# A router that works on raw rows, and a first expert pass without its empty combination

**Profiler page.** How to read it: one execution, slowest core, us unless ns; L and a number is a source line. 1 busy time by engine, 2 the same in 40 slices (tenths; PEclk the granted TensorE clock), 3 DMA queues, 4 the chain that set the end, 5 groups by cost and what they waited for, 6 DMA issues and landing times.

```text
span 1470.2 us, 18735 instructions
## 1 busy us (share of the span) xinstructions
PE 1429.7 (97%) x7652; PEld 1232.1 (84%) x7653; DVE 1189.6 (81%) x935; ACT 941.6 (64%) x729; POOL 141.9 (10%) x168
## 2 busy tenths in 40 slices
PE   7899999999979999999999999999999999999997
PEld 7898999988977888888888888888888888888885
DVE  3776655545986798899899899889989989988996
ACT  4534444434754677777777777767777767777774
POOL 0320453000950000000000000000000000000000
PEclk9999999999999999999999999999999999999999
DMA  6834676565355599999999999999999999999993
GB/s 223 266 130 160 209 251 238 184 197 177 116 189 184 203 359 373 379 354 370 339 355 371 375 366 360 360 351 357 370 371 350 365 352 364 346 376 385 360 358 139
DMA packets 206200, 438.60 MB, mean 298 GB/s; under 512 B 8561, under 2 KB 53745, under 8 KB 205345
## 3 DMA queue, kind: packets, MB, share of 16 engines
q1 hardware_dynamic: 203328, 427.95, 81.4%
q0 software_dynamic: 2784, 9.44, 1.7%
HBM read 430.02 MB, written 7.34 MB: 297 GB/s over the span
## 4 chain that ended last, share of the span: by engine, by line
PE 90%; DVE 3%; POOL 2%; SPq 2%; issue 2%; ACT 1%; DMA 0%; POOLq 0%; DVEq 0%; ACTq 0%
PE ps L1290 28%; PE ps L1292 28%; PE ps L1291 28%; POOL work L561 2%; PE ps L1627 2%; PE ps L1364 1%; DVE w_lo L341 1%; PE ps L1556 1%; PE ps L1557 1%; PE ps L1348 1%; SPq L361 1%; PE ps L1570 0%; PE ps L1571 0%; SPq L414 0%; ACT xs L701 0%
## 5 line engine op out<-in xcount | busy, mean ns | idle before, releaser
L341 DVE TENSOR_TENSOR w_lo<-raw,w_hi 128x2048 fp32r<-128x2048 f32 x399 | 921.8, 2313 | 176.6 <-ACT w_hi L336 174.5
L336 ACT ACTIVATE w_hi<-raw 128x2048 fp32r<-128x2048 f32 x399 | 763.9, 1916 | 255.0 <-PE ps L1292 238.3
L1290 PE MATMUL ps<-w_hi,xT_hi 128*128 128x512 f32 (+1 forms) x960 | 373.5, 389 | 1.4 <-DVE xT_lo L1174 1.4
L1292 PE MATMUL ps<-w_hi,xT_lo 128*128 128x512 f32 (+1 forms) x960 | 367.8, 383 | 0.0
L1291 PE MATMUL ps<-w_lo,xT_hi 128*128 128x512 f32 (+1 forms) x960 | 367.0, 382 | 0.0
L1290 PE MATMUL ps<-w_hi,act_hi 128*128 128x512 f32 x600 | 235.2, 392 | 4.9 <-DVE act_lo L1110 3.7
L1291 PE MATMUL ps<-w_lo,act_hi 128*128 128x512 f32 x600 | 234.3, 391 | 0.0
L1292 PE MATMUL ps<-w_hi,act_lo 128*128 128x512 f32 x600 | 234.3, 390 | 0.0
L1290 PEld LDWEIGHTS ps<-w_hi,xT_hi 128*128 128x128 f32 x960 | 180.5, 188 | 36.8 <-DVE w_lo L341 2.3
L1292 PEld LDWEIGHTS ps<-w_hi,xT_lo 128*128 128x128 f32 x960 | 180.4, 188 | 36.1
L1291 PEld LDWEIGHTS ps<-w_lo,xT_hi 128*128 128x128 f32 x960 | 180.7, 188 | 33.4
(11 more groups left out here) (219 smaller groups left out, 945.9 us busy)
## 6 DMA issues: line engine op xcount, KB each, us to landing
raw<-in_od_moe_w SPq DMA_DIRECT2D x336, 1024.0 KB, 6.6
raw<-in_ev_ffn_w SPq DMA_DIRECT2D x33, 1024.0 KB, 5.3
raw<-in_ev_w_in SPq DMA_DIRECT2D x14, 1024.0 KB, 10.1
raw<-in_od_w_pw SPq DMA_DIRECT2D x12, 1024.0 KB, 5.2
conv_mats<-mat_ring POOLq DMA_DIRECT2D x24, 256.0 KB, 4.8
raw<-conv_mats SPq DMA_DIRECT2D x6, 1024.0 KB, 4.8
raw<-in_ev_w_out SPq DMA_DIRECT2D x4, 1024.0 KB, 4.7
h<-in_x SPq DMA_DIRECT2D x2, 512.0 KB, 3.9
```

Of the source, the lines that this page charges most:

```text
L336: act.activation(hi_unit(k), raw[:, k % RAW, :], ACT.Copy).then_inc(hi_done, 1)
L341: dve.tensor_tensor(lo_unit(k), raw[:, k % RAW, :], hi_unit(k).bitcast(F32), ALU.subtract).then_inc(lo_done, 1)
L1290: pe.matmul(into, a_hi, b_hi, start=start, stop=False)
L1292: return pe.matmul(into, a_lo, b_hi, start=False, stop=stop)
```

**Timings so far.**

| what | value |
|---|---|
| time, median of 3 runs | 1471.72 us (1471.4 to 1472.3) |
| profiled execution: time, span | 1472.03 us, 1470.2 us |
| TensorE matmul busy | 1429.7 us, 97% |
| VectorE busy | 1189.6 us, 81% |
| ScalarE busy | 941.6 us, 64% |
| GpSimd busy | 141.9 us, 10% |
| chain that ended last | TensorE 90%, VectorE 3%, GpSimd 2%, ScalarE 1% |
| DMA, mean over the span | 298 GB/s |

**Reference program.**

```python
h = h + conformer_conv(...)
x = rmsnorm(h, od_norm_ffn)          # x * rsqrt(mean(x*x) + 1e-6) * weight
logits = x @ w_router                # (256, 8)
top_val, top_idx = lax.top_k(logits, 2)
gates = jax.nn.softmax(top_val, axis=-1)
for e in range(8):                   # dense_gate is zero but at the two chosen experts
    out = out + dense_gate[:, e:e + 1] * ((silu(x @ w1[e]) * (x @ w3[e])) @ w2[e])
h = h + out
return rmsnorm(h, final_norm)
```

**Patch.** The rows go to the router without their norm: the raw rows of the residual stream are turned, each token tile as soon as its residual is added, and the logits are computed by token tile, with tokens on the partitions, so that they need no turning back. The norm's weight is multiplied into the router's weights once, early in the kernel; the norm's per-token factor doesn't change the order of a token's logits and is multiplied only into the difference of the top two. The parts of the rows that the gather multiplies are made from the raw rows with the per-token factor, and the norm's weight is applied to the gathered columns, channel by channel, by ScalarE and VectorE (two instructions for each gathered pair of channels where there was one). The exponential and the gates move into pass 0. Pass 0 starts its first units while the last gathered channels are still being copied, and has no rounding of a previous result and no combination. The division of one unit of weights moves behind the counting of tokens, and nine products without use ahead of the transposes go while others are placed later.

```diff
+        def gathered_channel(xg, c, pair):
+
+            return xg[:, 256 * c:256 * c + (256 if pair else SLOTS)]
+
+        def gather_out(n, c, pair):
+
+            bank = ps[:, c // (2 if pair else 4) if n == 0 else 5, :]
+            return bank[:, 256 * (c % 2):256 * (c % 2 + 1)] if pair else bank[:, P * (c % 4):P * (c % 4 + 1)]
+
+        def gather_channels(r, pair):
+
+            return range(2 * r, 2 * r + 2) if pair else range(4 * r, 4 * r + 4)
...
-                    for r, v in ((V_BDW, od_b_dw), (V_LNG, od_ln_g), (V_LNB, od_ln_b)):
+                    for r, v in ((V_BDW, od_b_dw), (V_LNG, od_ln_g), (V_LNB, od_ln_b), (V_GAIN, od_norm_ffn)):
...
+            load_row(final_norm.unsqueeze(0))
             pool.wait_ge(ln_ready, 2)
             norm(3)
-            pool.wait_ge(xs_ready, 16)
-            load_row(final_norm.unsqueeze(0))
+            pool.wait_ge(xs_rest, TT)
+            pool.wait_ge(gates_ready, 1)
             norm(4)
...
-            squares(3)
-            for j in range(4):
-                act.wait_ge(turned, 12 + j + 1)
-                act.activation(xTf[:, 2 * j:2 * j + 2, :], ps[:, j, :].rearrange("p (c t) -> p c t", c=2),
-                               ACT.Copy).then_inc(xh_done, 1)
             for t in range(TT):
-                act.activation(xs_hi[:, t, :], xs[:, t, :], ACT.Copy).then_inc(xs_split, 1)
-            act.wait_ge(logits_done, 1)
-            act.activation(lgT[:, :], ps[0:E, 4, 0:T], ACT.Copy).then_inc(lgT_done, 1)
-            act.wait_ge(gd_ready, 1)
-            act.activation(ge[:, :], gd[:, :], ACT.Exp).then_inc(ge_done, 1)
+                act.wait_ge(res_added, 8 + 2 * (t + 1))
+                act.activation(xs[:, t, :], h[:, t, :], ACT.Square, accum_out=ss[:, t:t + 1]).then_inc(sq_done, 1)
+                if t == 0:
+                    for half in range(2):
+                        act.wait_ge(turned, 12 + half + 1)
+                        act.activation(hT[:, 0, 4 * half:4 * (half + 1), :],
+                                       ps[:, half, :].rearrange("p (c n) -> p c n", c=4), ACT.Copy).then_inc(hT_first, 1)
+            for t in range(TT):
+                act.wait_ge(rstd_ready, 6 + t + 1)
+                act.activation(xs_hi[:, t, :], h[:, t, :], ACT.Copy, scale=rstd[:, t:t + 1]).then_inc(xs_split, 1)
 
             def gather_hi(n, r, base, pair=True):
 
                 act.wait_ge(gathered, base + r + 1)
-                act.activation(gathered_part(xT_hi, r, pair), gather_bank(n, r, pair), ACT.Copy).then_inc(gath_hi, 1)
+                for c in gather_channels(r, pair):
+                    ins = act.activation(gathered_channel(xT_hi, c, pair), gather_out(n, c, pair), ACT.Copy,
+                                         scale=vecT[:, c, V_GAIN:V_GAIN + 1])
+                ins.then_inc(gath_hi, 1)
...
-                y_round(p)
+                if own_gather or p:
+                    y_round(p)
...
+                    if not own_gather and p == 0 and k == 1:
+                        act.wait_ge(gd_ready, 1)
+                        act.activation(ge[:, :], gd[:, :], ACT.Exp).then_inc(ge_done, 1)
...
+                    dve.wait_ge(router_in, 16)
+                    dve.tensor_tensor(router[:, :, :], router[:, :, :],
+                                      vecT[:, :, V_GAIN:V_GAIN + 1].to_broadcast([P, KD, E]),
+                                      ALU.mult).then_inc(router_scaled, 1)
                     dve.wait_ge(taps_turned, 1)
                     dve.tensor_copy(pair_taps[:, :, :], ps[:, 6, 0:HALVES * TAP_ROWS].rearrange("p (q r) -> p q r", q=HALVES)).then_inc(taps_ready, 1)
...
-            norm_rows(3)
-
-            dve.memset(ps[:, 6:8, :], 0.0).then_inc(moe_ready, 1)
-
-            dve.memset(gate_slot[:, :], 0.0).then_inc(comb_added, 1)
+            for half in range(2):
+                dve.wait_ge(turned, 12 + 2 + half + 1)
+                dve.tensor_copy(hT[:, 1, 4 * half:4 * (half + 1), :],
+                                ps[:, 2 + half, :].rearrange("p (c n) -> p c n", c=4)).then_inc(hT_second, 1)
             dve.memset(gate[:, :, E:E + 1], 0.0).then_inc(mul_done, 1)
             dve.memset(rank[:, :, E:E + 1], -1.0).then_inc(al_done, 1)
-            dve.memset(selT[:, :].bitcast(F32), 0.0).then_inc(selT_done, 1)
-            tick(DENSE - 1)
-            for t in range(TT):
-                dve.wait_ge(xs_split, t + 1)
-                dve.tensor_tensor(xs_lo[:, t, :], xs[:, t, :], xs_hi[:, t, :].bitcast(F32),
-                                  ALU.subtract).then_inc(xs_rest, 1)
-            dve.wait_ge(lg_turned, 1)
+            dve.wait_ge(logits_done, 1)
             link(dve.tensor_copy(lg[:, :, :], ps[:, 5, 0:TT * E].rearrange("p (t e) -> p t e", t=TT)))
             for t in range(TT):
                 ins = dve.max(top[:, t, :], lg[:, t, :])
             link(ins)
             for t in range(TT):
                 ins = dve.max_index(topi[:, t, :], top[:, t, :], lg[:, t, :])
-            dve.tensor_tensor(gd[:, :].unsqueeze(2), top[:, :, 1:2], top[:, :, 0:1], ALU.subtract).then_inc(gd_ready, 1)
             link(ins)
             link(dve.tensor_copy(topf[:, :, :], topi[:, :, 0:2]))
             for i in range(2):
-                for t in range(TT):
-                    ins = dve.tensor_scalar(oh[:, i, t, :], iota[:, 0:E], topf[:, t, i:i + 1], None, ALU.is_equal)
+                ins = dve.tensor_tensor(oh[:, i, :, :], iota[:, 0:E].unsqueeze(1).to_broadcast([P, TT, E]),
+                                        topf[:, :, i:i + 1].to_broadcast([P, TT, E]), ALU.is_equal)
             link(ins)
             dve.tensor_tensor(msk[:, :, :], oh[:, 0, :, :], oh[:, 1, :, :], ALU.add).then_inc(mask_ready, 1)
-            dve.wait_ge(ge_done, 1)
-            link(dve.tensor_scalar(gd[:, :], ge[:, :], 1.0, None, ALU.add))
-            link(dve.reciprocal(g12[:, :, 0], gd[:, :]))
-            link(dve.tensor_tensor(g12[:, :, 1], ge[:, :], g12[:, :, 0], ALU.mult))
-
+
+            def rest_of_rows(t):
+
+                dve.wait_ge(xs_split, t + 1)
+                dve.scalar_tensor_tensor(xs_lo[:, t, :], h[:, t, :], rstd[:, t:t + 1], xs_hi[:, t, :].bitcast(F32),
+                                         ALU.mult, ALU.subtract).then_inc(xs_rest, 1)
+
+            rest_of_rows(0)
             dve.wait_ge(rank_done, 1)
             dve.wait_ge(mask_ready, 1)
             ranks = ps[:, 4, 0:TT * E].rearrange("p (t e) -> p t e", t=TT)
-            for t in range(TT):
-                ins = dve.scalar_tensor_tensor(rank[:, t, 0:E], ranks[:, t, :], 1.0, msk[:, t, :], ALU.add, ALU.mult)
-            link(ins)
+            link(dve.scalar_tensor_tensor(rank[:, :, 0:E], ranks, 1.0, msk[:, :, :], ALU.add, ALU.mult))
...
             def gather_lo(n, r, base, pair=True):
                 dve.wait_ge(gath_hi, base + r + 1)
-                dve.tensor_tensor(gathered_part(xT_lo, r, pair), gather_bank(n, r, pair),
-                                  gathered_part(xT_hi, r, pair).bitcast(F32), ALU.subtract).then_inc(gath_lo, 1)
+                for c in gather_channels(r, pair):
+                    ins = dve.scalar_tensor_tensor(gathered_channel(xT_lo, c, pair), gather_out(n, c, pair),
+                                                   vecT[:, c, V_GAIN:V_GAIN + 1],
+                                                   gathered_channel(xT_hi, c, pair).bitcast(F32),
+                                                   ALU.mult, ALU.subtract)
...
-                y_rest(p)
+                if own_gather or p:
+                    y_rest(p)
...
-                    if k == 4:
+                    if k == 4 and (own_gather or p):
                         add_combined(p, 0)
-                    if k == 8:
+                    if k == 8 and (own_gather or p):
                         add_combined(p, 1)
+                    if not own_gather and p == 0 and k == 8:
+                        gates()
...
+            def gates():
+
+                dve.wait_ge(ge_done, 1)
+                link(dve.tensor_scalar(gd[:, :], ge[:, :], 1.0, None, ALU.add))
+                link(dve.reciprocal(g12[:, :, 0], gd[:, :]))
+                link(dve.tensor_tensor(g12[:, :, 1], ge[:, :], g12[:, :, 0], ALU.mult))
+                for t in range(TT):
+                    ins = dve.tensor_scalar(gate[:, t, 0:E], oh[:, 0, t, :], g12[:, t, 0:1], None, ALU.mult)
+                link(ins)
+                for t in range(TT):
+                    ins = dve.scalar_tensor_tensor(gate[:, t, 0:E], oh[:, 1, t, :], g12[:, t, 1:2], gate[:, t, 0:E],
+                                                   ALU.mult, ALU.add)
+                link(ins)
+                dve.tensor_copy(gate[:, :, E + 1:RC], gate[:, :, 0:E]).then_inc(gates_ready, 1)
+                weigh(0)
+
             select(0)
-
-            for t in range(TT):
-                ins = dve.tensor_scalar(gate[:, t, 0:E], oh[:, 0, t, :], g12[:, t, 0:1], None, ALU.mult)
-            link(ins)
```

(157 more changed lines are left out.)

**Predicted.** TensorE was taken as the limit, 97% busy, with one long break at the router (23.6 us). Terms 6.4 + 1.8 - 1.3 - 0.3 gave 6.6 us gained; forecast 1465.2 us, range 1462.0 to 1468.6.

**Outcome.** The edit hardly moved the run time (-0.47%).

| what | before | after |
|---|---|---|
| time, median | 1471.72 us | 1463.59 us (1463.16 to 1467.82) |
| ratio, 95% interval | | 0.9953 (0.9941 to 0.9966) |
| profiled execution: time, span | 1472.03, 1470.2 us | 1463.59, 1461.7 us |
| TensorE matmul busy | 1429.7 us | 1421.7 us |
| VectorE, ScalarE busy | 1189.6, 941.6 us | 1185.0, 943.1 us |

The kernel is 8.1 us faster, 0.55% by the medians. The times after stand in two groups: four executions at 1463.2 to 1463.6 us with a mean granted clock of 0.994, two at 1467.5 and 1467.8 us with 0.988.

The account below looks back on a forecast made before the run.

Parts of the forecast that it names:

- The logits no longer wait for the norm and for the division of the rows: Router head: raw rows are turned once the residual is added, so logits come at 469.2 instead of 474.3, 5.1 us earlier.
- The second part of the rows behind the selection against the counting that left it: Between selection and gather: tile 1's second part (1.1 us) enters, counting products (0.9 us) leave, about equal; gather starts near 474.6.
- The gather at its old length of 6.2 us: Router's gather: it keeps its length of 6.2 us and ends at 480.8.
- Expert products follow the gather at once: End of the gather: expert products no longer wait for the last pair's copies, 1.4 us after the gather's end.
- Pass 0: the absent combination (1.8 us) less the table load (1.3 us): Pass 0: eight combination products go, gaining 1.8 us; the exponential moves in with its table load, taking back 1.3 us.
- One more small load at the start: At the start: one more small load costs some 0.3 us.
- The path to the slower side: Logits, gather, pass 0: low clock plus stalls on table load and doubled copies eat the gain, about 1475 us; slower 0.04.

**Why the prediction held in its total, and where its steps missed.**

**The main cause.** The change took 8.7 us out of the stretch between the last product of the convolution module and the first expert product (487.21 to 478.54 us), and nothing in sum out of the pass behind it. Of the 8.7 us, about 5.0 come from an earlier start of the gather (479.5 to 474.5 us), 2.3 from its length (6.2 to 3.9 us), 1.4 from pass 0 no longer waiting for the last gathered pair's copies. Pass 0 then gave back 0.1 to 0.4 us (its second product starts 8.9 us earlier, a marker late in it 8.5 us), and the span shrank by 8.5 us (1470.2 to 1461.7), the median by 8.1 (1471.72 to 1463.59). So the shorter chain is the larger part of the gain, and the clock of the gather the second. The forecast was 1465.2 us; its own sum, 6.6 us off 1471.72, gives 1465.1.

That the total came out within 2 us owes something to errors of opposite sign: the gather's length brought 2.3 us that were not in the sum, and pass 0 brought nothing where the sum had 0.5 us. The range of 1462.0 to 1468.6 us holds the times at either clock.

**The logits no longer wait for the norm and for the division of the rows (forecast: 5.1 us).** Right in size, to 0.1 us: the logits' copy on VectorE starts at 469.17 instead of 474.23 us. With the logits held back until the rows had their norm, most of the gain was lost: the logits started 2.9 us later, the gather 5.7 us later, and the kernel took 1470.2 us. Part of that is clock: at the same mean clock of 0.988 the variant's executions stand some 3 us above the changed kernel's. So the path hangs on the logits, and the wait alone costs about its own length, as far as a clock averaged over the whole execution can tell.

The forecast named only the second part of the rows as what VectorE had to finish first. The trace before shows 3.4 us more ahead of that part, clearing of tiles and the division of a unit of weights (468.65 to 472.05 us), which the change moved away too. The logits of the old router were ready at 473.8 us. So emptying VectorE alone could have gained at most some 0.5 us, and early logits alone would have waited behind VectorE's work: the 5.1 us belong to both together. That is read from the traces; no run undid the one without the other.

**The second part of the rows behind the selection against the counting that left it (forecast: about equal).** Right: the remainder of tile 1's rows takes 1.2 us on the chain ahead of the gather, which starts at 474.47 us where 474.6 was forecast.

**The gather at its old length of 6.2 us.** This step failed, and it is the main miss of the sum: the gather took 3.9 us. Its length before was that of the lower clock level, granted at 0.53 from 480 to 485 us after TensorE had stood for 0.9 and 1.5 us between the logits and the gather; after the change the gaps were 0.3 and 1.0 us and the granted clock 1.00. With four products without use set into those gaps of the kernel before, the clock stayed at 1.00 in the profiled execution and the median fell from 1471.79 to 1469.43 us, by 2.4 us. So 2.4 us of the gain needed nothing of the new router; the rest, 1469.43 to 1463.59 us, is 5.8 us. The Trainium skill, "TensorE: Matmul & The Clock Gate", section "Part 1: The HAM clock gate", says that the gate knows two levels, half and full rate; this trace agrees, with gather products 0.21 us apart at a granted 0.50 (480 to 483 us, before) and 0.12 us apart at 1.00 (after).

The forecast had named the clock as the way to the slower side. The same cause worked both ways. Two of the six executions after took 1467.5 and 1467.8 us at a mean clock of 0.988, and of variants with the same router the profiled executions show the fall. In one, the changed kernel without the three products ahead of the gather, the narrow logit products, which that edit does not touch, took 4.8 us instead of 3.6, the clock stood at 0.50 from 470 to 480 us, and the execution took 1468.7 us. That the two slower executions of the changed kernel lost their 4 us in the same place is inferred from their mean clock, since they have no trace. Of the products at the low level after a kernel's start, the same page and section of the Trainium skill says that their number differs between runs of one kernel. The groups here, 4 us apart for one program, fit this, in the middle of a kernel.

**Expert products follow the gather at once (forecast: 1.4 us).** Right: the first expert product starts 0.1 us after the last gather product, where TensorE had waited for 1.4 us.

**Pass 0: the absent combination (1.8 us) less the table load (1.3 us).** This step failed too: it had 0.5 us of gain, and none came. The length of the combination was right, but the two terms are not independent, and the wait was larger. TensorE stopped for 1.6 us by the waits (1.7 us by its own starts, 489.06 to 491.01 us, less the usual 0.23) for the fifth unit, and two gaps of 0.2 and 0.1 us and slower starts followed; together this ate the 1.8 us. Eight products of the combination's size put back into pass 0 cost about 0.8 us at equal clock, as the stop shrank from 1.6 to 0.7 us: the first four hid in it. And with the exponential moved to ScalarE's idle time ahead of the gather, the stop vanished and the kernel took 1462.3 us. The forecast subtracted one table load of 1.28 us against about 1 us to spare. One load was indeed added to pass 0, since the reload for the next activation stood there before (492.27 us); but now both stand in a row between two units, with the exponential itself, and hold up the division by 2.8 us, where the one load had taken 1.3. The Trainium skill, "ScalarE: Activation LUTs", section "What ACT_TABLE_LOAD costs", puts a switch at 1.28 us for the load and 1.38 us more to drain. The load's 1.28 us agree. No drain shows here: the load starts 0.03 us after the activation ahead of it ends (481.38 + 1.92, load at 483.33), and the instruction behind the load 0.01 us after it (483.33 + 1.28, next at 484.62). The measurement decides.

**One more small load at the start (forecast: 0.3 us).** Too much: VectorE's residual addition starts at 463.66 instead of 463.61 us, 0.05 us later.

**The path to the slower side.** About 1475 us was named if the clock stayed low and pass 0 stalled on the table load and on the doubled copies of the gathered columns. The low clock and the stall on the table loads occur, but they cost some 4 and 1.6 us, and the shorter chain outweighs them: even the slower executions stand 4 us under the median of the kernel before. The doubled copies cost no wait that the trace shows: with the exponential moved away, the stall went, though the copies stayed.

What stays open: what sets the clock level in the new router. With three products of 256 columns set between the narrow ones, five executions stayed within 1465.3 to 1467.3 us, yet the clock fell even so behind the logits (granted 0.70 from 470 to 475 us).

**What to carry to other kernels.**

Where a chain of small steps separates two stretches of large products, look at the granted clock of the first large products behind it: their length is a term of the sum that a shorter chain, or a few products without use in its gaps, can change by itself. Before moving a small activation to another place, look which table loads stand around it there. Here the move put two loads in a row in front of work that TensorE waited for; the same activation in an idle stretch of ScalarE cost nothing that showed. What is removed from a stretch counts only as far as no new wait in the same stretch covers it.

**What was not expected of the hardware.**

One program shows several mean clocks, execution by execution, and its time goes with them. Of the 31 executions of the kernel before that ran beside the experiments, most took 1470.9 to 1472.8 us at a mean clock of about 0.991, five took 1468.1 to 1469.1 us at 0.994, and three 1473.7 to 1473.9 us at 0.988 to 0.991. No trace of one at 0.994 was kept, so where it gains is not shown. Nor is it shown why the kernel before with its gaps filled, at 1469.4 us, stands 1.0 us above those five. At 0.994 on both sides the change is worth about 5 us (medians 1468.4 and 1463.5, from different series), so the 8.1 us of the medians depend on which level each kernel draws more often.
